# First third of a conditioning matrix: loads of 512 or 1024 columns, four or eleven slots

**Trace summary.** How to read it: one execution, slowest core, us unless ns; L and a number is a source line. 1 busy time by engine, 2 the same in 40 slices (tenths; PEclk the granted TensorE clock), 3 DMA queues, 4 the chain that set the end, 5 groups by cost and what they waited for, 6 DMA issues and landing times.

```text
span 2915.0 us, 52072 instructions
## 1 busy us (share of the span) xinstructions
PE 2724.4 (93%) x19884; PEld 2472.7 (85%) x19888; DVE 1966.1 (67%) x2792; ACT 1186.0 (41%) x2223; POOL 1695.7 (58%) x1974
## 2 busy tenths in 40 slices
PE   5799899999989788998999999999999999999998
PEld 2287388889974557997999999999999999999998
DVE  2224699997877643225777777777777765677786
ACT  2211423333214433125455555555555565444432
POOL 0134244454340054446577777777777778889893
PEclk9999999999999999998999999999999999999999
DMA  8832265553249784442233443334334445434535
GB/s 279 282 97 63 61 187 156 180 180 85 74 128 316 229 249 122 125 133 80 86 105 117 124 123 117 117 113 135 105 115 130 121 143 151 139 109 136 144 120 143
DMA packets 542990, 409.59 MB, mean 141 GB/s; under 512 B 31928, under 2 KB 482132, under 8 KB 542164
## 3 DMA queue, kind: packets, MB, share of 16 engines
q1 hardware_dynamic: 516674, 363.25, 41.7%
q10 hardware_dynamic: 17387, 24.04, 2.7%
q0 software_dynamic: 8704, 19.27, 2.1%
HBM read 372.69 MB, written 34.50 MB: 140 GB/s over the span
## 4 chain that ended last, share of the span: by engine, by line
PE 74%; DVE 12%; POOL 5%; DMA 4%; issue 3%; ACT 2%; ACTq 0%; SPq 0%; DVEq 0%; POOLq 0%
PE ps L2160 32%; PE ps L1548 21%; PE ps L2109 7%; POOL wlo L998 4%; DMA raw<-in_w_ada 3%; PE ps L1582 3%; PE ps L2122 2%; DVE yb L2442 1%; DVE ye L2445 1%; DMA raw<-in_w_down 1%; DVE scP L2339 1%; DVE prod L2426 1%; PE ps L1758 1%; PE ps L1960 1%; PE ps L1714 1%
## 5 line engine op out<-in xcount | busy, mean ns | idle before, releaser
L998 POOL TENSOR_TENSOR wlo<-raw,whi 128x256 fp32r<-128x256 f32 x992 | 966.5, 1006 | 281.8 <-ACT whi L1369 279.8
L949 POOL TENSOR_TENSOR wlo<-raw,whi 128x256 fp32r<-128x256 f32 (+1 forms) x424 | 357.8, 874 | 467.5 <-ACT whi L1048 467.5
L1369 ACT ACTIVATE whi<-raw 128x512 fp32r<-128x512 f32 x620 | 387.8, 630 | 449.6 <-PE ps L2160 203.5
L2160 PE MATMUL ps<-XH,whi 128*128 128x288 f32 x1344 | 398.3, 296 | 6.3 <-POOL wlo L998 6.3
L2160 PE MATMUL ps<-XH,wlo 128*128 128x288 f32 x1344 | 398.3, 296 | 0.0
L2160 PE MATMUL ps<-XL,whi 128*128 128x288 f32 x1344 | 398.1, 296 | 0.0
L1548 PE MATMUL ps<-XH,whi 128*128 128x288 f32 (+1 forms) x1760 | 390.6, 303 | 7.5 <-POOL wlo L949 6.0
L2160 PE MATMUL ps<-x1R,whi 128*128 128x288 f32 x1344 | 397.4, 296 | 0.0
L1548 PE MATMUL ps<-XL,whi 128*128 128x288 f32 (+1 forms) x1760 | 379.0, 296 | 0.0
L1548 PE MATMUL ps<-XH,wlo 128*128 128x288 f32 (+1 forms) x1760 | 377.7, 296 | 0.0
L2109 PE MATMUL ps<-fH,whi 128*128 128x288 f32 x1120 | 335.1, 299 | 25.1 <-POOL wlo L998 19.7
(11 more groups left out here) (405 smaller groups left out, 5576.2 us busy)
## 6 DMA issues: line engine op xcount, KB each, us to landing
raw<-in_w_ada SPq DMA_DIRECT2D x192, 512.0 KB, 4.8
raw<-in_w_up SPq DMA_DIRECT2D x176, 512.0 KB, 4.3
raw<-in_w_down SPq DMA_DIRECT2D x160, 256.0 KB, 3.8
raw<-in_w_in SPq DMA_DIRECT2D x68, 512.0 KB, 5.5
Vp<-in_cache_v POOLq DMA_DIRECT2D x128, 128.0 KB, 4.3
raw<-in_w_out SPq DMA_DIRECT2D x32, 512.0 KB, 4.0
fR<-f_far ACTq DMA_DIRECT2D x28, 576.0 KB, 4.7
f_far<-four SPq DMA_DIRECT2D x40, 288.0 KB, 2.7
```

Source lines behind the costliest of these rows:

```text
L949: last = G.tensor_tensor(l[:, a:a + width // 4], raw_of(u, m)[:, a:a + width // 4], h[:, a:a + width // 4].bitcast(F32), ALU.subtract)
L998: last = G.tensor_tensor(lp[:, a:a + 256], src[:, a:a + 256], hp[:, a:a + 256].bitcast(F32), ALU.subtract)
L1369: A.activation(w_half(whi, i, p, h), form_of(p)[:, h * 512:h * 512 + 512], ACT.Copy).then_inc(s_hi, 1)
L2160: ins = mm(dst, wt, x(4 * h + k), start=h + k == 0 and wt is a and x is xh, stop=h == 1 and k == 3 and wt is b)
```

**Starting point.**

| | before |
|---|---|
| median time of 3 runs | 2918.35 us |
| profiled execution | span 2915.0 us, its own time on the device |
| lowest and highest timed run beside it | 2912.24 and 2922.84 us |
| TensorE busy | 2724.4 us (93%) |
| VectorE, ScalarE, GpSimd busy | 67%, 41%, 58% |
| DMA | 409.59 MB, mean 141 GB/s |
| chain that ended last, by engine | PE 74%, DVE 12%, POOL 5%, DMA 4% |

**Reference program.**

```python
def _ada(c, w_ada, b_ada):
    m = jnp.dot(jax.nn.silu(c), w_ada) + b_ada
    return jnp.split(m[:, None, :], 6, axis=-1)

def _prompt_layer(x, c, lp):
    sh1, sc1, gt1, sh2, sc2, gt2 = _ada(c, lp['w_ada'], lp['b_ada'])
    h = _rmsnorm(x, lp['norm1']) * (1 + sc1) + sh1
    z = jnp.dot(h, lp['w_in'])
    ...
```

**Patch.** The same 64 transfers of 512 KB are now 128 rows by 1024 columns, so that a row in memory is 4 KB long and not 2 KB, and they go through eleven slots (four in `raw`, seven in space that is not yet in use). A block is 1024 outputs: 16 transfers into two banks. The order is the first half of the scale, the first half of the shift, the second halves. VectorE and ScalarE make the operand in two halves of eight channel tiles, one after half of the transfers, one after all. The loops of these blocks are unrolled, the x transposes have all of block 2 between them, and the first eight channel tiles of the projection are spread over blocks 3 and 4. Some semaphores are used again later for other transfers, with an offset.

```diff
+FIRST, WIDE = (2, 0, 3, 1), 11
...
-        xsq = at(XB + 8 * TB, "xsq", [128, 2, D])
+        xsq = at(o_w, "xsq", [128, 2, D])
         rx = small[:, 4, 0:5]
         rawE = at(o_sc, "rawE", [128, 2, 1024])
+        rawT = at(o_w + XB, "rawT", [128, 3, 1024])
+        rawX = at(XB + 8 * TB, "rawX", [128, 4, 1024])
...
+        s_wide = s_raw + [sem(f"s_wide{n}") for n in range(4, WIDE)]
...
+        def wide_slot(n):
+            r = n % WIDE
+            return raw[:, r, :] if r < 4 else rawT[:, r - 4, :] if r < 7 else rawX[:, r - 7, :]
...
-            ada(Tally(U_ADA), 0, 4, lambda m: multiplied(m - 4) if m >= 4 else None)
-            with sp.Fori(1, 4) as i:
-                ada(Tally(U_ADA, i, 8), 0, i + 4, lambda m: multiplied(i * 8 + m - 4))
             def first_units(h):
 
                 for c in range(2):
                     sp.dma_start(rawE[:, c, :].rearrange("p (k n) -> p k n", n=128),
                                  rows(win[h * 1024:h * 1024 + 1024, C_QI + 128 * c:C_QI + 128 * c + 128], 8)).then_inc(s_early, 16)
 
-            for i in range(4, 8):
-                ada(Tally(U_ADA, i, 8), 0, i - 4, lambda m: multiplied(i * 8 + m - 4))
-                if i == 4:
+            for n in range(ADA1):
+                if n >= WIDE:
+                    multiplied(n - WIDE)
+                q, kt = FIRST[n // KT], n % KT
+                sp.dma_start(wide_slot(n), w_ada[0, kt * 128:kt * 128 + 128, q * 1024:q * 1024 + 1024]).then_inc(s_wide[n % WIDE], 16)
+                if n == 23:
                     first_units(0)
-                elif i == 5:
+                elif n == 55:
                     sp.wait_ge(s_early, 32)
                     taken(Tally(U_IDX).index(1))
                     first_units(1)
+            def raw_again(k):
+                multiplied(ADA1 // WIDE * WIDE + k)
+                sp.sem_inc(s_raw[k], 16 * (ADA1 // 4 - 6))
 
             for c in range(2):
-                chunk(Tally(U_IDX, 1, 4), 2 * c, win, 256 + C_QI + 128 * c, before=lambda h: multiplied(ADA1 - 4 + 2 * c + h))
+                chunk(Tally(U_IDX, 1, 4), 2 * c, win, 256 + C_QI + 128 * c, before=lambda h: raw_again(2 * c + h))
...
+            def wide_rows(p):
+                act.wait_ge(s_au, KT * (p + 1))
+                A.activation(adr[:, :], bank(4), ACT.Copy)
+                A.activation(stage[:, :], bank(5), ACT.Copy).then_inc(s_adr, 2)
+                act.wait_ge(s_adt, 2 * p + 2)
+                for j in range(8):
+                    c = 8 * FIRST[p] + j
+                    last = A.activation(adaT[:, c, :], bank(6, 128, j * NC, j * NC + NC), ACT.Identity, bias=vT[:, 1, c:c + 1])
+                last.then_inc(s_ade, 2)
...
-            for n in range(4):
-                ada_rows(4 + n, n)
-            for n in range(4):
-                ada_rows(n, 4 + n)
-                operand_hi(0, 4 * n, 4 * n + 4)
-                if n in (0, 2):
-                    hi(Tally(U_IDX), n, 2)
+            wide_rows(0)
+            wide_rows(1)
+            hi(Tally(U_IDX), 0, 2)
+            operand_hi(0, 0, 8)
+            wide_rows(2)
+            hi(Tally(U_IDX), 2, 2)
+            wide_rows(3)
+            operand_hi(0, 8, 16)
...
+            def wide_units(n0, n1):
+                for n in range(n0, n1):
+                    p, kt = n // KT, n % KT
+                    if p and kt == 0:
+                        pe.wait_ge(s_adr, 2 * p)
+                    pe.wait_ge(s_wide[n % WIDE], 16 * (n // WIDE + 1))
+                    for c in range(2):
+                        g = 32 * ((kt + 2 * c) % 4)
+                        ins = mm(ps_all[g:g + 32, 4 + c, :], csT[:, kt, :], wide_slot(n)[:, c * 512:c * 512 + 512],
+                                 start=kt < 4, stop=kt >= KT - 4)
+                    ins.then_inc(s_au, 1)
+            def wide_sums(p):
+                pe.wait_ge(s_adr, 2 * p + 2)
+                w(pe, s_ade, 2 * p)
+                for j in range(8):
+                    src = (adr, stage)[j // 4]
+                    ins = mm(bank(6, 128, j * NC, j * NC + NC), src[:, j % 4 * 128:j % 4 * 128 + 128], cc("fold"), start=True, stop=True)
+                ins.then_inc(s_adt, 2)
...
-            ada(Tally(U_ADA), 0, 0)
+            pe.wait_ge(s_cTe, 1)
+            wide_units(0, KT)
             for n in range(20):
                 tt, q = n // 4, n % 4
                 r = 128 if tt < 4 else NS
-                if n % 5 in (1, 3):
-                    ada_unit(Tally(U_ADA), 8, n // 5 * 2 + n % 5 // 2)
+                if n == 1:
+                    pe.wait_ge(s_vTe, 2)
+                    wide_sums(0)
+                if n % 5:
+                    wide_units(KT + n // 5 * 4 + n % 5 - 1, KT + n // 5 * 4 + n % 5)
                 pe.wait_ge(s_xs, tt + 1)
                 w(pe, s_xe, n - 3)
                 for j in range(4):
@@ -1619,7 +1671,7 @@
                     ins = tr(bank(n % 4, 128, j * 128, j * 128 + r), xN[0:r, tt, c:c + 128], ident[0:r, 0:r])
...
-            ada_sum(1)
+            wide_sums(1)
...
-            with pe.Fori(2, 6) as i:
-                ada(Tally(U_ADA, i, 8), 0, i)
-            two_tiles(0, 4)
-            ada(Tally(U_ADA, 6, 8), 0, 6)
-            two_tiles(4, 8)
-            ada(Tally(U_ADA, 7, 8), 0, 7)
+            wide_units(32, 44)
+            two_tiles(0, 2)
+            wide_units(44, 46)
+            two_tiles(2, 4)
+            wide_units(46, 48)
+            wide_sums(2)
+            wide_units(48, 52)
+            two_tiles(4, 6)
+            wide_units(52, 56)
+            two_tiles(6, 8)
+            wide_units(56, 64)
+            wide_sums(3)
             two_tiles(8, 16)
...
+            def modulation(norm, sc, k0=0, n=KT):
+                k1 = min(k0 + n, KT)
+                link(STT(modA[:, k0:k1, :], adaT[:, sc + k0:sc + k1, :], 1.0,
+                         norm()[:, k0:k1].unsqueeze(2).to_broadcast([128, k1 - k0, NC]), ALU.add, ALU.mult))
+            def operand(sh, k0, k1):
+                for k in range(k0, k1 + 1):
+                    if k < k1:
+                        t, src = tmp[:, k % 2, :], xT[:, k, :]
                         TS(t[:, 0:SEQ], src[:, 0:SEQ], modA[:, k, 0:1], adaT[:, sh + k, 0:1], ALU.mult, ALU.add)
                         link(TT(by8(t[:, SEQ:T]), by8(src[:, SEQ:T]), modA[:, k, 1:].unsqueeze(2).to_broadcast([128, DB, DS]),
                                 ALU.mult))
                         TT(by8(t[:, SEQ:T]), by8(t[:, SEQ:T]), adaT[:, sh + k, 1:].unsqueeze(2).to_broadcast([128, DB, DS]),
                            ALU.add).then_inc(s_ht, 1)
-                    if k:
-                        dve.wait_ge(s_hh, n0 * KT + k)
+                    if k > k0:
+                        dve.wait_ge(s_hh, k)
                         TT(XL[:, k - 1, :], tmp[:, (k - 1) % 2, :], XH[:, k - 1, :].bitcast(F32), ALU.subtract).then_inc(s_X, 1)
-                        dve.wait_ge(s_X, at0 + k)
+                        dve.wait_ge(s_X, k)
             dve.wait_ge(s_xe, 20)
             dve.wait_ge(s_ade, 4)
-            modulation(n1, 16)
-            operand(0, 0, True)
+            modulation(n1, 16, 0, 8)
+            operand(0, 0, 8)
+            dve.wait_ge(s_ade, 8)
+            modulation(n1, 16, 8, 8)
+            operand(0, 8, 16)
```

More of the change, by code:

```diff
@@ L404, in layer_program @@
         s_qsw = sem("s_qsw")
-        s_kw, s_kwv, s_kit, s_kie, s_kio = [sem(n) for n in ("s_kw", "s_kwv", "s_kit", "s_kie", "s_kio")]
+        s_kw, s_kwv, s_kit, s_kie = [sem(n) for n in ("s_kw", "s_kwv", "s_kit", "s_kie")]
         s_is, s_ir, s_ia = sem("s_is"), sem("s_ir"), sem("s_ia")
@@ L408, in layer_program @@
         s_scD = sem("s_scD")
-        s_stn, s_stt, s_ste, s_sg, s_a = [sem(n) for n in ("s_stn", "s_stt", "s_ste", "s_sg", "s_a")]
+        s_stt, s_ste, s_sg, s_a = [sem(n) for n in ("s_stt", "s_ste", "s_sg", "s_a")]
         s_at, s_ae, s_ao = sem("s_at"), sem("s_ae"), sem("s_ao")
@@ L438, in layer_program @@
         s_fot, s_foe, s_foo = sem("s_fot"), sem("s_foe"), [sem("s_foo0"), sem("s_foo1")]
-        s_yt, s_ye, s_yo = sem("s_yt"), sem("s_ye"), [sem(f"s_yo{n}") for n in range(4)]
-        s_end = sem("s_end")
+        s_yt, s_ye, s_yo = sem("s_yt"), sem("s_ye"), [After(s_wide[4 + n], 96) for n in range(4)]
+        s_stn, s_end, s_kio = After(s_wide[8], 96), After(s_wide[9], 80), After(s_wide[10], 80)
         block = ctx.enter_context(nc.Block())
@@ L677, in _ @@
                 kid_load(sp, n)
-            sp.dma_start(nconv_s[0, :, 0:22, :], state_conv[0, :, 8:30, :]).then_inc(s_end, 16)
+            sp.dma_start(nconv_s[0, :, 0:22, :], state_conv[0, :, 8:30, :]).then_inc(s_end.sem, 16)
             sp.wait_ge(s_kie, 1)
             sp.dma_start(nki_p[0, 0].rearrange("(n p) d -> p n d", p=128),
-                         stage[:, 0:256].rearrange("p (n d) -> p n d", d=IDXD)).then_inc(s_kio, 16)
-            sp.dma_start(nki_s[0].rearrange("b t d -> (b t) d"), kS[:, 0:IDXD]).then_inc(s_kio, 16)
```

(21 more changed lines are left out.)

**Predicted.** Up to about 151 us the kernel was taken as bound by loading 33.5 MB of the conditioning matrix. Loads 18 us earlier less 5 us at the longer end gave 13 us gained: 2905 us, between 2892 and 2916.

**Effect.** Change in run time: -0.92%.

| | before | after |
|---|---|---|
| median time | 2915.3 us (2909.98 to 2922.84) | 2889.49 us (2885.44 to 2893.36) |
| ratio | | 0.9908, 95% interval 0.989 to 0.9927 |
| span of the profiled execution | 2915.0 us | 2890.3 us |

The kernel is faster by 25.8 us in the medians and by 24.7 us in the spans. Nearly all of it arises at the start of the program: counted from the first weights of the following stage (164.78 us before, 141.72 after), the rest of the two profiled executions takes 2750.2 and 2748.6 us. Here is the head of the page after.

What follows compares the result with a forecast made beforehand.

Steps and rivals of the forecast that it cites:

- The direction and the mechanism: Matrix loads at the start: eleven slots keep the queue full during TensorE's other work; 13 us gained, faster at 0.68.
- the rate of a full queue: Loads before 150 us: at 325 GB/s throughout, the last transfer comes 18 us earlier, near 132 us.
- longer rows: Matrix loads: rows of 4 KB may raise the transfer rate itself; no size was given.
- The longer end: Last sum to next weights: eight tiles wait instead of four, 19 us instead of 13.7, so 5 lost.
- the forecast pace: Channel tiles behind the last sum: 1.64 us each, 13.1 us for eight.
- The rival: Start loads: early ones hold back input rows, last transfer does not move, longer end remains; 2923 us; slower had 0.07.

**Why the prediction was wrong.**

**The direction and the mechanism held.** The forecast was a gain of 13 us, 2905 us, because more slots (buffers of one 512 KB transfer each) keep the queue of loads full while TensorE does other work. Measured were 25.8 us, outside the range of 2892 to 2916.

**The main cause of the gain is the eleven slots.** With four slots in the new order the kernel took 1.0028 of the time before with 2 KB rows and 1.001 with 4 KB rows; with eleven slots 0.992 and 0.9908. So in the new order the slots are worth about 1.0% or 30 us at either row length; eleven slots in the old order were not tried. The row length is worth 0.1 to 0.2% and its intervals overlap at either number of slots, so it is not shown to matter.

**What failed is the rate of a full queue.** The prediction read 325 GB/s at a DMA share of 0.97, in one window with four slots, as what the loads can move, and so put the last transfer 18 us earlier. With eleven slots and the very same 2 KB rows, 376 GB/s were moved from 45 to 118 us, against 280 before; with 4 KB rows 387. The last transfer came 31.6 us earlier, not 18. Up to the product of that transfer the two kernels moved nearly the same bytes, 42.4 and 42.8 MB by rate and time, so the higher mean rate accounts for the whole difference (it is the last number; before, then after):

```profile
0.00:149.94 149.94, 96.47 (x508) 39.84 (x508) 39.51 (x93) 36.42 (x66) 11.78 (x22) 0.91 0.88 283
```
```profile
0.00:118.29 118.29, 85.16 (x501) 38.93 (x501) 38.34 (x78) 31.64 (x57) 10.73 (x20) 0.91 1.02 362
```

A smaller part is a term that the prediction put at nothing, the new order itself: with four slots and 2 KB rows it multiplies the last transfer 5.6 us earlier than the kernel before. Seven more slots make that 30.1 us, and the 4 KB rows 31.6 (with four slots they make it 1.7 us later instead). Each of these is read from one profiled execution.

The better rate was in the trace before, inside the very window that was read. Here are its 17 us, from 115 to 132, in 40 slices of 0.4 us:

```profile
DMA  9999999999999999999300926999999999999799
GB/s 343 343 330 296 293 294 311 347 381 390 386 390 381 390 390 390 386 390 376 140 0 0 87 48 188 386 410 400 419 405 400 410 405 390 386 390 333 275 357 366
```

TensorE was on its first projection tiles from 116.0 to 122.5 us and freed no slot; the four slots filled, and the rate fell to nothing near 124 us. For over 4 us before that and again behind it, it was 376 to 419 GB/s. The 325 are the mean over all of this. Eleven slots with the same rows held the higher rate, here from 60 to 80 us in slices of 0.5 us:

```profile
GB/s 362 385 393 385 389 397 385 385 397 377 385 385 393 385 393 385 381 389 393 377 385 389 389 389 385 385 381 393 393 381 385 401 377 373 385 401 385 389 377 385
```

The mean share of busy DMA engines told little of the rate that was left: per unit of share the kernel before moved 280 / 0.87 = 322 GB/s from 45 to 118 us, and with eleven slots of 2 KB rows 376 / 1.06 = 355.

The waits tell less than these slices. TensorE's waits for the loads between 45 us and the last transfer were 23.3 us and are now 1.6, so they show 21.7 of the 31.6 us. TensorE's busy time up to the last transfer fell too, from 96.47 to 85.16 us, which was not followed. SyncE's waits for a free slot, up to 155 us, were 101.2 us before (in total, times, longest):

```profile
SPq L595 <- PE ps L1582: 101.2, 47, 17.2
```

They are still 63.9 us after the change, where the queue never runs dry from 45 to 118 us. A loader that waits for a slot does not show an idle queue while other transfers are under way.

**Why longer rows bring so little.** The prediction left open whether they raise the rate. With eleven slots, from 60 to 80 us, the queue moves 386 GB/s with 2 KB rows and 404 with 4 KB, 5% more, and from 45 to 118 us 376 and 387, 3% more. But TensorE is busy for 69 of these 73 us in both, and waits for loads 2.1 us with 2 KB rows and 1.6 us with 4 KB. So a higher rate has little left to shorten, and the last transfer comes 1.5 us earlier by it: after the change the chain of waits stands on TensorE from 45 to 81 us and on ScalarE and VectorE, which make the first half of the operand, up to 100 us, and no longer on the loads. The Trainium skill, "Perfetto Trace Analysis", section "DMA Optimizations", says that batching small transfers into larger ones, with 2 KB to 4 KB as an example, can improve the throughput dramatically. The transfers here stay at 512 KB, so no run tests that of whole transfers; of the rows inside them this case does not bear it out: 281 GB/s at 2 KB and 272 at 4 KB with four slots, 376 and 387 with eleven.

**The longer end was seen, but priced too low and by another path.** The prediction took the end as a chain of channel tiles: eight tiles behind the last sum and not four were to cost 5 us, for an end of 19 us. It cost 8.6 us (22.3 us and not 13.7). The eight tiles ran at the forecast pace, from 125.23 to 136.65 us, and were done 17.3 us behind the last sum. But the next weights wait for TensorE, not for the tiles. Before, TensorE had tiles ready and began its last 96 products 1.6 us after the copy of the sum (at 152.61 us); after the change it waits 4.39 us for the first tile and begins 7.5 us after it (at 126.87 us): 5.9 of the 8.6 us. From there it is busy without a break until the next weights, so the other tiles delay nothing.

The remaining 2.7 us are in the products, and here TensorE's clock was missed: from their start to the next weights they take 14.85 us, and took 12.17 at full clock before. TensorE starts on them at a granted clock of 0.50, the lower of its two levels (1.2 GHz). The products before, then the wait and the products after:

```profile
152.60:164.80 12.20, 12.20 (x94) 12.20 (x94) 7.06 (x17) 3.51 (x9) 0.00 (x0) 1.00 0.35 84
```
```profile
122.50:126.90 4.40, 0.03 (x1) 0.06 (x1) 2.76 (x9) 2.74 (x10) 0.00 (x0) 0.51 0.20 48
126.90:132.70 5.80, 5.80 (x24) 5.80 (x25) 5.55 (x16) 2.09 (x4) 0.00 (x0) 0.50 0.00 0
132.70:141.70 9.00, 9.00 (x70) 9.00 (x69) 4.51 (x10) 2.02 (x3) 0.00 (x0) 0.99 0.01 2
```

No run was made to part the clock from the rest, but the kernel with eleven slots and 2 KB rows comes close to one: the same work, the same wait of 4.39 us, and a granted clock of 0.76 in the first 5.8 us behind it.

```profile
128.40:134.20 5.80, 5.80 (x34) 5.80 (x35) 5.55 (x16) 2.06 (x4) 0.00 (x0) 0.76 0.00 0
```

Its products take 13.4 us, and its end 20.9 us, 1.4 less.

**The rival did not come.** The strongest rival of the prediction said that the eleven early loads hold the input rows back and the last transfer does not move. Half of it is true: ScalarE squares the last input rows from 43.00 us and not 29.96. But TensorE multiplies the first transfers meanwhile, and 322 GB/s instead of 297 move in the first 45 us.

**The sum, as measured:** 31.6 us from the loads, less 8.6 us at the end, is 23.1 us at the next weights; the remaining 1.6 us of the spans arise later and were not followed.

**What to carry to other kernels.**

When the loader waits for a consumer to free a slot and the consumer in turn waits for loads, the mean rate of a window is no ceiling, however high its DMA share: read the rate in slices short enough to part the stretches in which the queue is full from those in which it ran dry, and count the slots before the bytes per row. Work that is gathered behind the last load comes back at the end: price it on the engine that does it last, from its first input on, and look whether a wait just before cost that engine its clock.

**What the runs showed of the hardware.**

- One core's loads held 404 GB/s from 60 to 80 us with 4 KB rows, with slices of half a us up to 434. This fits the Trainium skill, "DMA: Bandwidth & Descriptors", section "Specifications", which states 435 GB/s as the ceiling of the fabric. The lower figure there, about 358 GB/s, is given as half of a memory stack's 716 GB/s for two cores; with one core running this kernel it was exceeded.
- The mean DMA share rises above 1 with a full queue (1.06 from 45 to 118 us with eleven slots of 2 KB rows), so 0.97 does not mean a full queue: in the kernel before, the window from 115 to 132 us has this share and 325 GB/s, and in it the rate was nothing near 124 us.
- A wait of 4.39 us with nothing else on TensorE was followed by products at half clock for 5.8 us, 24 matmul records where the next 9.0 us at full clock have 70. Behind the same wait in the kernel with eleven slots and 2 KB rows, 5.8 us have 34 records at a granted clock of 0.76.
